# Stationaries of the expert matmuls read 128 columns wide instead of 80

### Which function is being tuned?

```python
def expert_choice_ffn(h, w_router, w_gate, w_up, w_down):
    bsz, t, _ = h.shape
    cap = EC_CAPACITY * t // N_EXPERTS
    aff = jax.nn.softmax((h @ w_router).astype(jnp.float32), axis=-1)
    gate, idx = lax.top_k(jnp.swapaxes(aff, 1, 2), cap)
    bi = jnp.arange(bsz)[:, None, None]
    xe = h[bi, idx]
    a = jnp.einsum('becd,edf->becf', xe, w_gate)
    u = jnp.einsum('becd,edf->becf', xe, w_up)
    ye = jnp.einsum('becf,efd->becd', jax.nn.silu(a) * u, w_down) * gate[..., None].astype(h.dtype)
    return jnp.zeros_like(h).at[bi, idx].add(ye)
```

### What was edited?

The high and the low part of the stationaries share one tile, 80 columns of high and then 80 of low for each 128-row step, with 48 columns of zeros at the end (two such groups for the hidden slices). Each stationary is read from its start for 128 columns: its own 80 and the 48 that follow. The output takes all 128 rows of the bank, of which the last 48 are read by nobody. The number of matmuls, their moving operands and the tiles' order are the same.

```diff
--- before.py
+++ after.py
@@ -2348,10 +2348,16 @@
         ssq, root, rstd = (sb(n, [P, TT]) for n in ("y_ssq", "y_root", "y_rstd"))
         x1, row, squares = w[:, 0:TT], (w[:, TT], w[:, TT + 1]), w[:, TT + 2]
         xe = [sb(f"xe{b}", [CAP, D]) for b in range(2)]
-        x_hi, x_lo = (sb(n, [P, KT, CAP], F32R) for n in ("xeT_hi", "xeT_lo"))
+        x_all = sb("xeT", [P, KT * 2 * CAP + P - CAP], F32R)
+        x_hi, x_lo = ([x_all[:, 2 * CAP * kk + CAP * low:2 * CAP * kk + CAP * low + P] for kk in range(KT)]
+                      for low in range(2))
+        x_pairs = x_all[:, 0:KT * 2 * CAP].rearrange("p (k c) -> p k c", k=KT)
         sg = sb("silu_gate", [CAP, HALF])
         hr = sb("hidden_rows", [CAP, HALF])
-        h_hi, h_lo = (sb(n, [P, FT, CAP], F32R) for n in ("hiddenT_hi", "hiddenT_lo"))
+        h_all = sb("hiddenT", [P, 2, 4 * 2 * CAP + P - CAP], F32R)
+        h_hi, h_lo = ([h_all[:, f // 4, 2 * CAP * (f % 4) + CAP * low:2 * CAP * (f % 4) + CAP * low + P]
+                       for f in range(FT)] for low in range(2))
+        h_pairs = [h_all[:, c, 0:4 * 2 * CAP].rearrange("p (k c) -> p k c", k=4) for c in range(2)]
         ye = [sb(f"ye{b}", [CAP, D]) for b in range(2)]
         s = {n: k.sem("expert_" + n) for n in ("xe_landed0", "xe_landed1", "xe_turned", "x_high", "x_low", "we_low",
                                    "we_used", "silu_done", "hidden", "h_turned", "h_high", "h_lowed", "ye_done",
@@ -2436,9 +2442,9 @@
 
                 def three(out, a_hi, a_lo, n, q, first, last):
                     hi, lo = w_hi[n][:, q, :], w_lo[n][:, q, :]
-                    pe.matmul(out[0:CAP, :], a_hi, hi, start=first, stop=False)
-                    pe.matmul(out[0:CAP, :], a_hi, lo, start=False, stop=False)
-                    return pe.matmul(out[0:CAP, :], a_lo, hi, start=False, stop=last)
+                    pe.matmul(out[:], a_hi, hi, start=first, stop=False)
+                    pe.matmul(out[:], a_hi, lo, start=False, stop=False)
+                    return pe.matmul(out[:], a_lo, hi, start=False, stop=last)
 
                 def body(i, b, more):
                     pe.wait_ge(s["x_low"], i * 8 + (4 * b + 4))
@@ -2452,7 +2458,7 @@
                         pe.wait_ge(s["we_low"], i * (2 * EXP_TILES) + (EXP_TILES * b + j + 1))
                         for q in range(4):
                             kk = 4 * part + q
-                            mm = three(out, x_hi[:, kk, :], x_lo[:, kk, :], j % NSPLIT, q, kk == 0, kk == KT - 1)
+                            mm = three(out, x_hi[kk], x_lo[kk], j % NSPLIT, q, kk == 0, kk == KT - 1)
                         mm.then_inc(s["we_used"], 1)
                         if j == 9:
                             turn_hidden(i, b, 0)
@@ -2470,7 +2476,7 @@
                             pe.wait_ge(s["ye_done"], i * 8 + (4 * b + 5))
                         for q in range(4):
                             f = 4 * half + q
-                            mm = three(down_bank[c], h_hi[:, f, :], h_lo[:, f, :], j % NSPLIT, q, f == 0, f == FT - 1)
+                            mm = three(down_bank[c], h_hi[f], h_lo[f], j % NSPLIT, q, f == 0, f == FT - 1)
                         mm.then_inc(s["we_used"], 1)
                         if t == 1:
                             turn_hidden(i, b, 1)
@@ -2496,7 +2502,7 @@
 
                 def x_high(e, r):
                     act.wait_ge(s["xe_turned"], 4 * e + r + 1)
-                    act.activation(x_hi[:, 4 * r:4 * r + 4, :], h4(x_bank(e, r)[:])[:, :, 0:CAP], ACT.Copy
+                    act.activation(x_pairs[:, 4 * r:4 * r + 4, 0:CAP], h4(x_bank(e, r)[:])[:, :, 0:CAP], ACT.Copy
                                    ).then_inc(s["x_high"], 1)
 
                 def silu(e, c):
@@ -2506,7 +2512,7 @@
 
                 def hidden_high(e, c):
                     act.wait_ge(s["h_turned"], 2 * e + c + 2)
-                    act.activation(h_hi[:, 4 * c:4 * c + 4, :], h4(h_bank[:])[:, :, 0:CAP], ACT.Copy
+                    act.activation(h_pairs[c][:, :, 0:CAP], h4(h_bank[:])[:, :, 0:CAP], ACT.Copy
                                    ).then_inc(s["h_high"], 1)
 
                 def gated(e, c):
@@ -2559,8 +2565,8 @@
 
                 def x_low(e, r):
                     dve.wait_ge(s["x_high"], 4 * e + r + 1)
-                    dve.tensor_tensor(x_lo[:, 4 * r:4 * r + 4, :], h4(x_bank(e, r)[:])[:, :, 0:CAP],
-                                      x_hi[:, 4 * r:4 * r + 4, :].bitcast(F32), ALU.subtract).then_inc(s["x_low"], 1)
+                    dve.tensor_tensor(x_pairs[:, 4 * r:4 * r + 4, CAP:2 * CAP], h4(x_bank(e, r)[:])[:, :, 0:CAP],
+                                      x_pairs[:, 4 * r:4 * r + 4, 0:CAP].bitcast(F32), ALU.subtract).then_inc(s["x_low"], 1)
 
                 def hidden(e, c):
                     dve.wait_ge(s["silu_done"], 2 * e + c + 1)
@@ -2570,9 +2576,12 @@
 
                 def hidden_low(e, c):
                     dve.wait_ge(s["h_high"], 2 * e + c + 1)
-                    dve.tensor_tensor(h_lo[:, 4 * c:4 * c + 4, :], h4(h_bank[:])[:, :, 0:CAP],
-                                      h_hi[:, 4 * c:4 * c + 4, :].bitcast(F32), ALU.subtract).then_inc(s["h_lowed"], 1)
-
+                    dve.tensor_tensor(h_pairs[c][:, :, CAP:2 * CAP], h4(h_bank[:])[:, :, 0:CAP],
+                                      h_pairs[c][:, :, 0:CAP].bitcast(F32), ALU.subtract).then_inc(s["h_lowed"], 1)
+
+                dve.memset(x_all[:, KT * 2 * CAP:].bitcast(F32), 0.0)
+                dve.memset(h_all[:, :, 4 * 2 * CAP:].bitcast(F32), 0.0)
+                dve.drain()
                 for n in range(EARLY_SPLIT):
                     low(n)
                 for r in range(4):
```

### What does the profiler show before the change?

One profiled execution on the slowest core, in us unless ns is written; L12 is line 12 of the kernel. 1 busy time (PEld: TensorE's weight loads), 2 busy tenths in 40 slices (PEclk: granted clock), 3 DMA queues, 4 the chain that ended last, 5 costly groups with the idle time before them and its releaser, 6 DMA issues. The chain is left out here.

```text
span 3468.0 us, 48349 instructions
## 1 busy us (share of the span) xinstructions
PE 3281.3 (95%) x19680; PEld 2709.8 (78%) x19680; DVE 2291.9 (66%) x2436; ACT 1768.7 (51%) x2260; POOL 298.5 (9%) x302
## 2 busy tenths in 40 slices
PE   5899998999999999999979999959999999999995
PEld 0799998989999998999869998846666666666663
DVE  1587547656665666445574352678888888888886
ACT  2455323323433233666573233537777777777774
POOL 0000000001100001311212000010000100100000
PEclk8999999999999999999989999979999999999997
DMA  9422323545455553312436333869999999999998
GB/s 414 164 91 84 148 111 123 178 165 187 169 185 185 177 184 107 77 38 74 122 86 211 121 132 134 308 228 349 390 399 396 376 395 398 386 384 395 396 372 324
DMA packets 176358, 794.42 MB, mean 229 GB/s; under 512 B 17460, under 2 KB 70068, under 8 KB 96948
## 3 DMA queue, kind: packets, MB, share of 16 engines
q1 hardware_dynamic: 158180, 699.81, 54.0%
q0 software_dynamic: 17136, 86.91, 7.6%
q10 hardware_dynamic: 864, 5.27, 0.4%
HBM read 729.48 MB, written 62.46 MB: 228 GB/s over the span
## 5 line engine op out<-in xcount | busy, mean ns | idle before, releaser
L2557 DVE TENSOR_TENSOR expert_lo<-expert_ring,first_expert_hi 128x2048 fp32r<-128x2048 f32 x288 | 660.0, 2292 | 111.7 <-ACT first_expert_hi L2494 108.0
L2494 ACT ACTIVATE first_expert_hi<-expert_ring 128x2048 fp32r<-128x2048 f32 x285 | 546.9, 1919 | 175.0 <-PE bank L2441 175.0
L2440 PE MATMUL bank<-expert_lo,xeT_hi 128*80 128x512 f32 x1024 | 402.1, 393 | 0.0
L472 PE MATMUL bank<-h_hi,part_hi 128*128 128x320 f32 x960 | 301.6, 314 | 8.2 <-DVE part_lo_x L860 4.5
L2439 PE MATMUL bank<-first_expert_hi,xeT_hi 128*80 128x512 f32 x768 | 303.2, 395 | 1.2 <-DVE xeT_lo L2562 1.2
L2441 PE MATMUL bank<-first_expert_hi,xeT_lo 128*80 128x512 f32 x768 | 299.2, 390 | 0.0
L472 PE MATMUL bank<-h_lo,part_hi 128*128 128x320 f32 x960 | 298.2, 311 | 0.0
L860 DVE TENSOR_TENSOR part_lo_x<-part_x,part_hi 128x1024 fp32r<-128x1024 f32 x120 | 149.3, 1245 | 152.7 <-ACT part_hi L684 145.5
L2557 DVE TENSOR_TENSOR expert_lo<-expert_ring,expert_hi 128x2048 fp32r<-128x2048 f32 x96 | 219.6, 2287 | 43.5 <-ACT expert_hi L2494 43.5
L684 ACT ACTIVATE part_hi<-part_x 128x1024 fp32r<-128x1024 f32 x120 | 127.3, 1061 | 217.3 <-PE bank L472 197.6
L472 PE MATMUL bank<-s_hi,part_hi 128*128 128x320 f32 x720 | 226.7, 315 | 4.0 <-DVE part_lo_x L860 4.0
(11 more groups left out here) (406 smaller groups left out, 7630.5 us busy)
## 6 DMA issues: line engine op xcount, KB each, us to landing
expert_ring<-d_wgate SPq DMA_DIRECT2D x128, 1024.0 KB, 7.3
expert_ring<-d_wup_e SPq DMA_DIRECT2D x128, 1024.0 KB, 7.8
expert_ring<-d_wdown SPq DMA_DIRECT2D x128, 1024.0 KB, 10.3
mod_slot<-d_wmod SPq DMA_DIRECT2D x56, 1024.0 KB, 6.7
part_b<-d_win SPq DMA_DIRECT2D x90, 512.0 KB, 3.2
front_ring<-d_wmod SPq DMA_DIRECT2D x40, 1024.0 KB, 8.3
front_ring<-d_win SPq DMA_DIRECT2D x29, 1024.0 KB, 4.8
d_proj<-out_rows POOLq DMA_DIRECT2D x86, 320.0 KB, 2.4
```

The source lines that it names most:

```text
L472: mm = pe.matmul(part_bank[j][:, 0:HALF_T], w, a[:, kk, :], start=(kk == 0 and x == 0), stop=(kk == HALF_K - 1 and x == 2))
L2440: pe.matmul(out[0:CAP, :], a_hi, lo, start=False, stop=False)
L2494: act.activation(w_hi[n % NSPLIT][:], w[:, n % NSLOT].rearrange("p (k n) -> p k n", n=HALF), ACT.Copy).then_inc(s["we_high"], 1)
L2557: dve.tensor_tensor(w_lo[n % NSPLIT][:], w[:, n % NSLOT].rearrange("p (k n) -> p k n", n=HALF), w_hi[n % NSPLIT][:].bitcast(F32), ALU.subt ...
```

### How fast was the old version?

| what | value |
|---|---|
| time, median of 3 (lowest to highest) | 3466.98 us (3464.6 to 3468.55) |
| span of the profiled execution, first to last instruction | 3468.0 us |
| mean granted TensorE clock, as a share of 2.4 GHz | 0.976 |
| TensorE matmul busy | 3281.3 us (95%) |
| weight loads busy | 2709.8 us (78%) |
| VectorE busy | 2291.9 us (66%) |
| ScalarE busy | 1768.7 us (51%) |
| HBM traffic over the span | 228 GB/s |

### What was predicted before the run?

The prediction took the expert stretch as bound by TensorE: shorter matmul spacing saves 16 us, with some 3 us of rounding uncertainty, and memsets and a drain cost 0.5 us. It forecast 3451 us, range 3443 to 3466.

### Faster or slower?

The edit hardly moved the run time (+0.29%).

The changed kernel takes 3477.24 us (median, 3475.31 to 3478.91) against 3467.76 us for the kernel before in the same runs: a ratio of 1.0029, 95% interval 1.0021 to 1.0037. It is slower by about 9.5 us, where 16 us less were forecast.

The account below looks back on a forecast made before the run.

Parts of the forecast that it names:

- The step that failed: Expert matmuls: given the merge's 128-wide stationaries, their spacing falls from 0.230 to 0.2265 us, 16 us less over 4608 matmuls.
- TensorE's spacing does set the end: Expert phase: TensorE is busy throughout each 200 us window, so changing the matmuls' spacing changes the end directly.
- the DMA limit that was the argument for no change: Expert tiles: about 1.5% more than 387 to 389 GB/s is needed; a limit leaves time unchanged; within 0.2%: 0.13.
- The rival named as the strongest way to be slower: Expert stationaries starting at multiples of 320 bytes load in proportion to columns: 10 ns per matmul, 3513 us; slower: 0.07.
- the faster load: Stationaries of 128 columns: the skill ties fast weight load to them; the merge's shorter spacing was read as agreeing.
- That the transposes stay as they are: Expert phase: the 384 transposes were taken as unchanged by the change.
- That two small memsets and a drain cost an estimated 0.5 us: Added instructions of the change: they come once and add an estimated 0.5 us.

### Why was the prediction wrong?

**The main cause.** The time was to fall by 16 us because each expert matmul would start 226.5 ns after the last one instead of 230. It rose by 9.5 us because the mean distance went from 229.7 to 232.4 ns: 4441 x 2.66 ns = 11.8 us more. At 128 columns the distance goes by where the stationaries start, and the places that this change gives them are not those of the merge. At the same offsets, in tiles that share no bytes, the gate and up matmuls again take 232 to 233 ns. With 128 columns at a pitch of 512 bytes, a start at 320 within 512 bytes gives 234.2 ns and 3485.93 us; the same tile moved to 224 gives 226.7 ns in its flat stretches and 3455.47 us. How the 2.66 ns split between the wider read and the new places is open: the change altered both, and no run read the new places 80 wide.

**The step that failed.** It took the spacing of the merge for a property of the stationary's width. The merge differed from the experts in a second thing that a trace's rows do not print: where the stationaries start relative to the moving weights. Two widths at two sets of places show that neither factor carries the answer alone (means over the phase, without the intervals right behind transposes):

| stationaries' places | 80 columns | 128 columns |
|---|---|---|
| two tiles, each in steps of 320 bytes | 229.7 ns (before) | not run |
| one tile, steps of 640 bytes, low part 320 behind the high | not run | 232.4 ns (the change) |
| pitch 512 bytes, start 320 within 512 | 231.3 ns | 234.2 ns |
| pitch 512 bytes, start 224 within 512 | 233.2 ns | 227.2 ns |

**What was right.** TensorE's spacing does set the end, and the merge's spacing could be had here. With the stationaries moved to 224 the kernel took 3455.47 us, within the range that was forecast for the change, and the DMA followed with 391 GB/s at a share of 1.01, so the DMA limit that was the argument for no change did not appear.

**The rival named as the strongest way to be slower** (the load grows in proportion to its columns, and with it each interval by 10 ns, 3513 us) had the direction, but a wrong size, 2.66 ns in a stream, and its mechanism does not hold in a stream: at a start of 224 the 128-column matmuls come 6.0 ns sooner than those of 80 columns. Only where the load cannot hide did it come close to a cost by columns: behind each group of transposes the next interval grew from 278.5 to 315.0 ns, 36.5 ns for 48 columns, 2.8 us in all. The trace shows the load itself at 148 ns with 80 columns and 188 with 128. The Trainium skill (TensorE: Matmul & The Clock Gate, LDWEIGHTS) gives columns / 1.2 ns, an estimated 40 ns for 48 columns. The trace agrees on the difference, with 36.5 and 40; its whole loads are longer than the 67 and 107 ns estimated by that rule.

The prediction had also read the merge's shorter spacing as agreeing with the faster load that the Trainium skill (TensorE: Matmul & The Clock Gate, Weight-path perf modes) ties to stationaries of 128 columns. That section asks for a type other than FP32 as well. The trace prints these stationaries as f32, and the 128-column load took longer, 188 ns for 148, so no run here shows that faster load, and the reading was wrong.

**That the transposes stay as they are** missed these 2.8 us: the transposes did, the matmuls behind them did not.

**That two small memsets and a drain cost an estimated 0.5 us** seems to have had the wrong sign. They come just as GpSimd issues the first gather and put VectorE's first low part off by some 0.3 us; the gather's instruction took 0.97 us instead of 2.79 and the tokens landed after 5.66 us instead of 10.31. Of ten profiled kernels the three without memsets needed 9.9 to 10.3 us for this gather and the seven with them 5.6 to 6.5. No run changed the memsets alone, so this link is seen in all runs but not isolated, and the shorter instruction accounts for only 1.8 of the 4.65 us. The Trainium skill (SBUF — State Buffer, SBUF: two separate sides) says that a VectorE operation with two SBUF inputs and a GpSimd operation that reads SBUF share a port pair, and that the one that starts first holds it for its whole instruction. The low part reads two SBUF tiles and the gather its row numbers. In eight of the ten kernels the order of starts agrees: the low part starts 0.34 to 0.35 us ahead of the three long gathers and 2.2 to 3.8 us behind five of the short ones. In the changed kernel and in its copy moved by 32 bytes it starts 0.02 us ahead of a gather that is short all the same, so the order of starts alone does not settle it.

**What stays open.** Why 80 columns are worst at the place that is best for 128, and whether 224 counts by itself or because the moving weights start there too, was not settled: no run moved the weights. Nor is it known why, at that place and 128 columns, the first intervals behind each group of transposes vary from 225 to 235 ns before the flat 226.7, or whether the columns read or the rows written make the difference by width, since every run changed them together. In the merge, where the moving weights start at 480 and the stationaries at 224 or 480 within 512 bytes, nearly all distances are 226 to 227 ns, so agreement within 256 bytes would fit both; three failing places and one that works do not prove it. Traffic by other engines is unlikely as the cause, since the distance at one position in an expert repeats with a standard deviation of about 0.5 ns, in the kernels before and after, while transfers come and go.

### What carries over to other kernels?

A spacing read from another phase carries over only with everything that sets it: before pricing a change of a matmul's shape by such rows, compare the start addresses of both operands as well as shape and type. A few nanoseconds on thousands of back-to-back matmuls are worth a test of the tile's place, since 416 bytes of padding moved one version of this kernel by 30 us. An instruction of little cost at the head of a phase may change when another engine gets through, so look at the first few microseconds of a phase by themselves.

### What did the runs show of the hardware?

- A stream of matmuls with 512 moving columns at the full granted clock ran at a flat 226.7 ns or in repeating patterns of 224 to 238 ns with means of 229.7 to 234.2, by the width and the start of the stationaries; at one width and start (128 columns, 224 within 512 bytes) it was flat, but uneven for some eight intervals behind transposes. At the lower clock (0.50 granted), at the head of the expert phase, the interval was 427 ns in all ten profiles, for either width; 512 columns at 1.2 GHz are 426.7 ns.
- With 320 moving columns, in two phases ahead of the experts, the distances came in a pattern from 143 to 150 ns or nearly flat at 146 to 147, and the means were 146.5 to 146.7 either way: an uneven pattern did not cost time there.
- Right behind transposes the interval with a 128-column load is 36.5 ns longer than with one of 80 columns. Inside a stream the same two loads (188 and 148 ns) made it 2.9 ns longer at a start of 320 and 6.0 ns shorter at 224.
